# The embedding gate's weights: one casting load from f32 against a cast to DRAM and four bf16 loads

### What is the reference?

```python
x1 = layer_norm(DN_ALPHA * x + mix, ln1_g, ln1_b)
ff = jnp.square(jax.nn.relu(x1 @ w_up + b_up)) @ w_down + b_down      # 1024x4096, 4096x1024
ple = jax.nn.sigmoid(x1 @ w_ple_gate + b_ple_gate) * (p @ w_ple)      # gate 1024x1024, p has 256 columns
x2 = layer_norm(DN_ALPHA * x1 + ff + ple, ln2_g, ln2_b)
```

### What does the change do?

The load of `w_pg` by GpSimd, which waited for the eighth of the 32 tiles of hidden columns in block 0, is gone. GpSimd's queue casts `w_pg` into DRAM (two pieces of 512 rows) behind the load of `Wout`. SyncE's queue loads `Wpg` from there in four quarters, each behind one of the first groups; the loads of the next block's tokens and of `bpg` move by a place or two.

```diff
-    casts = [("w_up", 1024, 4096, 128), ("w_down", 4096, 1024, 256)]
+    casts = [("w_up", 1024, 4096, 128), ("w_down", 4096, 1024, 256), ("w_pg", 1024, 1024, 512)]
@@ SyncE, after the first two load_group() and bdn
+            def load_pg(i):
+
+                if i == 0:
+                    sp.wait_ge(cast_pg, 32)
+                sp.dma_start(out=Wpg[:, 2 * i:2 * i + 2, :], in_=wsc["w_pg"][256 * i:256 * i + 256, :].rearrange("(a p) n -> p a n", p=128)).then_inc(ld_wpg, 16)
+            load_x(1, 0)
+            load_pg(0)
@@ SyncE, in the loop over groups, behind load_group()
-                    if bi == 0 and 1 <= cg <= 4:
-                        load_x(1, cg - 1)
-                    elif bi == 0 and cg == 5:
+                    if bi == 0 and cg in (0, 2, 3):
+                        load_x(1, {0: 1, 2: 2, 3: 3}[cg])
+                    elif bi == 0 and cg in (1, 4, 5):
+                        load_pg({1: 1, 4: 2, 5: 3}[cg])
+                    elif bi == 0 and cg == 6:
                         sp.dma_start(out=bpg, in_=dr["bc_bpg"]).then_inc(ld_bpg, 16)
@@ GpSimd's queue
             load(Wout, "w_out", 0, ld_wout)
+            cast("w_pg", 0, 2, cast_pg)
             g.wait_ge(pe_done, at("pe", "Gs"))
             load(Wple, "w_ple", 0, ld_wple)
@@
             load_p(0)
-            g.wait_ge(pe_done, at("pe", "up", 0, 7, 0))
-            load(Wpg, "w_pg", 0, ld_wpg)
@@ TensorE, before the first branch
-                    t.wait_ge(ld_wpg, 16)
+                    t.wait_ge(ld_wpg, 64)
```

More of the change, by code:

```diff
@@ L342, in build @@
         ld_p = sem("ld_p")
-        cast_up, cast_down = sem("cast_up"), sem("cast_down")
+        cast_up, cast_down, cast_pg = sem("cast_up"), sem("cast_down"), sem("cast_pg")
         ring_full = [sem(f"ring_full{i}") for i in range(NRING)]
```

### Where does the old version spend its time?

One profiled execution on the slowest core, in us unless ns is written; L12 is line 12 of the kernel. 1 busy time (PEld: TensorE's weight loads), 2 busy tenths in 40 slices (PEclk: granted clock), 3 DMA queues, 4 the chain that ended last, 5 costly groups with the idle time before them and its releaser, 6 DMA issues.

```text
span 1089.7 us, 17937 instructions; the slowest of 8 cores (1076.4 to 1089.7 us)
## 1 busy us (share of the span) xinstructions
PE 968.2 (89%) x5746; PEld 490.1 (45%) x5746; DVE 687.1 (63%) x1125; ACT 309.8 (28%) x461; POOL 111.1 (10%) x178
## 2 busy tenths in 40 slices
PE   1579957789999999887999999999999999999991
PEld 0245534356445446532444444444443446764440
DVE  6387888793555567552783596844878755931458
ACT  3345654444532213232100233001330003530000
POOL 2003470000000020000000010100101001000003
PEclk9789977899999999897999999999999999999996
DMA  9998998503719092387343367233581434553202
GB/s 112 163 118 98 115 116 106 91 21 65 125 36 175 39 118 38 106 162 211 121 155 109 108 205 246 79 116 88 173 282 51 129 104 126 173 177 116 78 30 80
DMA packets 99105, 129.65 MB, mean 119 GB/s; under 512 B 7555, under 2 KB 89350, under 8 KB 98502
## 3 DMA queue, kind: packets, MB, share of 16 engines
q1 hardware_dynamic: 80438, 91.72, 27.0%
q0 software_dynamic: 18576, 36.78, 26.6%
HBM read 154.38 MB, written 25.55 MB: 165 GB/s over the span
## 4 chain that ended last, share of the span: by engine, by line
PE 78%; DMA 9%; DVE 7%; issue 3%; ACT 2%; POOL 1%; DVEq 0%; SPq 0%; ACTq 0%; POOLq 0%
PE psa L1421 52%; PE psb L1421 24%; DMA xJ<-xT 3%; DMA ring<-sc_w_up 3%; DMA Wu<-w_in 2%; DVE strm L589 1%; DVE psa L598 1%; DVE vb L589 1%; PE psa L1745 1%; DMA o_y<-strm 1%; PE psb L1456 1%; ACT CAp L1197 1%; DVE lst L614 1%; DVE strm L598 1%; DMA strm<-x_tok 1%
## 5 line engine op out<-in xcount | busy, mean ns | idle before, releaser
L1421 PE MATMUL psa<-x1T,ring 128*128 128x512 bf16 (+1 forms) x1280 | 232.3, 342 | 13.9 <-DMA ring<-sc_w_up 13.3
L1421 PE MATMUL psb<-ring,hid 128*128 128x512 bf16 x1024 | 229.4, 379 | 0.0
L1421 PEld LDWEIGHTS psa<-x1T,ring 128*128 128x128 bf16 x1280 | 121.9, 98 | 123.9 <-issue 26.3
L1421 PEld LDWEIGHTS psb<-ring,hid 128*128 128x128 bf16 x1024 | 99.2, 98 | 118.7 <-issue 1.7
L589 DVE TENSOR_TENSOR hid<-rl 128x512 bf16<-128x512 f32 (+1 forms) x160 | 93.8, 587 | 88.3 <-ACT rl L1200 85.6
L1200 ACT ACTIVATE rl<-psa,cst 128x512 f32<-128x512 f32 (+1 forms) x160 | 96.7, 605 | 153.4 <-PE psa L1421 147.7
L1200 ACT ACTIVATE pgt<-pgt 128x512 f32<-128x512 f32 (+1 forms) x34 | 21.4, 629 | 310.9 <-DVE pgt L589 310.9
L1200 ACT ACTIVATE sig<-psa,bhalf 128x512 f32<-128x512 f32 (+1 forms) x100 | 60.2, 605 | 137.0 <-PE psa L1421 126.7
L589 DVE TENSOR_TENSOR pgt<-psa,bpg 128x512 f32<-128x512 f32 (+1 forms) x34 | 23.5, 690 | 92.8 <-PE psa L1421 92.3
L1421 PE MATMUL psa<-xJ,Wub 128*128 128x512 bf16 (+1 forms) x160 | 38.0, 404 | 34.5 <-DMA xJ<-xT 34.5
L1421 PE MATMUL psa<-xJ,Wgb 128*128 128x512 bf16 (+1 forms) x320 | 63.7, 343 | 3.2 <-DVE vb L589 3.2
(11 more groups left out here) (195 smaller groups left out, 1165.7 us busy)
## 6 DMA issues: line engine op xcount, KB each, us to landing
ring<-sc_w_up SPq DMA_DIRECT2D x128, 256.0 KB, 4.5
ring<-sc_w_down SPq DMA_DIRECT2D x128, 256.0 KB, 3.7
sc_w_up<-w_up POOLq DMA_DIRECT2D x8, 1024.0 KB, 25.9
sc_w_down<-w_down POOLq DMA_DIRECT2D x16, 512.0 KB, 12.3
strm<-x_tok SPq DMA_DIRECT2D x16, 512.0 KB, 8.3
o_y<-strm SPq DMA_DIRECT2D x16, 512.0 KB, 5.6
xJ<-xT POOLq DMA_DIRECT2D x3, 1024.0 KB, 30.0
Wgb<-w_in POOLq DMA_DIRECT2D x2, 1024.0 KB, 25.8
```

What stands on the lines that cost most here:

```text
L1421: return t.matmul(out, lhsT=lhsT, rhs=rhs, start=start, stop=stop, **kw)
```

### How fast was the old version?

| what | value |
|---|---|
| time, median of 3 runs | 1093.29 us (1090.62 to 1096.05) |
| profiled execution, its own time | 1091.22 us |
| its span (core 1, the slowest) | 1089.7 us |
| spans of the 8 cores | 1076.4 to 1089.7 us |
| PE busy | 968.2 us (89% of the span) |
| chain that ended last | PE 78%, DMA 9%, DVE 7% |
| landing of `Wpg<-w_pg` (2 MB as bf16, one issue) | 27.7 us |
| landing of `sc_w_up<-w_up` (1 MB each, median) | 25.9 us |
| landing of `ring<-sc_w_up` (256 KB each, median) | 4.5 us |
| first use of `Wpg` by PE | 557.07 us |

### Did it help?

Faster: a run takes 0.82% less time than it did.

| what | before | after |
|---|---|---|
| time, median of 21 runs each | 1094.72 us | 1086.14 us (lowest 1081.03) |
| ratio | | 0.9918, 95% interval 0.9903 to 0.9933 |
| span of the profiled execution, slowest core | 1089.7 us | 1091.4 us |
| spans of the 8 cores, profiled execution | 1076.4 to 1089.7 us | 1065.7 to 1091.4 us |

The change makes the kernel about 9 us faster. One execution before (1191.80 us) and two after (1141.10 and 1243.81 us) were disturbed, and the ratio leaves them out. The profiled execution after took 1093.03 us, well above the median, so its span can't be set against the one of before. What can be compared is the length of stages inside it, on all eight cores. The stages are marked by three events: the first issue of the token loads of block 0 (x), the first 'up' matmul, and the first w_out matmul behind the 'up' phase.

What follows compares the result with a forecast made beforehand. Weight arrival was taken to bound TensorE in block 0's first 'up' phase: 17.5 us lost, less 2.3 and 0.8, leaves 14.4; less 1 to 2 for short ring waits, net 13 us faster, 1080 us, range 1073 to 1089.

Steps and rivals of the forecast that it cites:

- The main cause of the gain: First 'up' phase, block 0: Wpg's f32 load (4 MB read) covers the stretch where TensorE lacks weights; about 17.5 us lost.
- a later stretch of the kernel before: Window 640:660: 269 GB/s moved with PE busy 20.00 of 20, so about 220 GB/s in the 'up' phase fits.
- a gain of 14.4 us: First 'up' phase, block 0: 17.5 us lost, less 2.3 for the slow start and 0.8 for an early ring wait.
- 1 to 2 for short ring waits: First 'up' phase, block 0: allowance of 1 to 2 us for short ring waits behind the new quarters.
- what is saved reaches the end: After the first 'up' phase: all later work is PE-bound, so the saving reaches the end; net 13 us faster.
- The step that failed: Software queue ahead of the w_down casts: two casts expected nearly free, as 360:380 shows a DMA share of 0.01.
- The forecast way to a slower time: Casts delay Wple and w_down casts, ring groups some 3 us late in eight groups: 1100 us; slower by over 0.5%: 0.05.

### Why was the prediction right, and where it was short?

The forecast was 1080 us, 13 us below 1093 us; measured was a median of 1086.14 us, or 8.6 us below the 1094.72 us that the kernel before took over the same number of runs.

**The main cause of the gain, as forecast.** The 2 MB tile (as bf16) of gate weights used to be loaded in one casting DMA (4 MB read) in the first 'up' phase of the feed-forward, exactly when TensorE needs a fresh 1 MB group of w_up every 6.9 us. TensorE waited 10.3 us for the ring there (median of the cores). With bf16 quarters behind the groups it waits 1.7 us, and the phase takes 59.2 instead of 71.1 us. The forecast read from a later stretch of the kernel before that 269 GB/s can be moved with TensorE busy 20.00 of 20 us, so that four smaller loads beside the ring would not starve it; the trace after shows the same in the phase itself, with 235 GB/s in 494:514 of core 3. The forecast for the phase was a gain of 14.4 us less 1 to 2 for short ring waits; with the early cast out of the way it gained 13.1 us (71.1 to 58.0), as it stands 11.9. The 14.4 us were read on core 1, whose phase took 74.1 us, where the median core took 71.1 us; the same sum on the median core gives about 11.4 us (an estimate, 14.4 less the difference), so the agreement of the size is in part luck. The forecast also held that what is saved reaches the end, as later work is bound by TensorE: from the first w_out matmul behind the phase to the end the median core took 561.0 us before and 562.2 us after.

**Both halves of the change carry it.** With the f32 load only cut into quarters the kernel took 1083.62 us, with half the bytes in one burst 1080.02 us, with both and a well-placed cast 1071.83 us, against 1091.01 us for the kernel before beside them. The ratios are 0.9934 (0.9901 to 0.9967), 0.99 (0.9869 to 0.9931) and 0.9832 (0.9796 to 0.9868), so each half helps by itself, and which helps more isn't shown. The load with half the bytes also no longer casts, and these two were not separated.

**The step that failed: the two casts were taken to be nearly free.** The reason given was that they join GpSimd's queue ahead of the w_down casts, while the window 360:380 us of core 1 before shows a DMA share of 0.01. They cost 5.8 us in the median and 10.2 us on the worst core, in the stretch from the token loads' issue to the 'up' phase. The quiet stretch is real, but the casts start before it. On core 3 they are issued at 329.84 us, right behind the 2 MB load of Wout, and the DMA share at 340:350 was 1.06 already before the change. Into that busy stretch fall the four token loads of block 0. Their landing was at most 16.8 us on any core and became up to 36.0 us. On core 3 before, VectorE took the first tile 15.9 us after its issue and another each 5.2 us; the first had landed after 9.3 us, so it had 6.6 us of slack. After, it landed after 25.4 us: VectorE waited 9.8 us for it and TensorE 6.8 us for VectorE. Three of the eight cores lost nothing in this stretch; VectorE's waits for the tiles were at most 4.6 us in total there. Adding only the cast to the kernel before brought the same loss in this stretch (116.9 to 124.2 us), though in the time of the whole kernel, 1094.92 us against 1091.01 us, it isn't clear of the noise (ratio 1.005, 0.9996 to 1.0103). Holding the cast until those tiles are in took it away (116.9 us), and brought the kernel to 0.9832 of before (0.9796 to 0.9868) instead of 0.9918. So the forecast looked only at what the cast could delay in its own queue, Wple and the w_down casts, and not at the token loads that SyncE's queue has in flight at the same time. The Trainium skill, "DMA: Bandwidth & Descriptors", section "Issuing engines are not separate DMA queues", says that transfers issued from different engines run on the same 16 DMA engines and interleave; the trace agrees, with a cast on GpSimd's queue that takes token loads on SyncE's queue from 13.0 to 31.6 us (median landing, core 3).

**The forecast way to a slower time did not come.** It was that the casts hold up Wple and the w_down casts and that the quarters push the ring groups late, to 1100 us. Wple landed only after 43.0 us on core 3 instead of 23.4, and nothing waited for it there, nor did TensorE wait for a w_down group; the quarters left ring waits of 0.7 us in the median once the cast was moved. What is left of ring waits after the change, up to 4.3 us on a core, comes mostly as one wait behind 68 or 70 matmuls, which is in the third group of 32. It was smaller with the cast held (at most 2.5 us in all), but what sets it was not isolated.

### What carries over to other kernels?

A DMA added "in a quiet stretch" has to be held there by a wait. Here, with none, it was issued 0.9 us behind the last load of its queue, 30 us ahead of the quiet stretch, and was in flight while the token loads were. Before it is called free, look at every queue's loads in flight from its issue to its landing, and at when their users first ask for them. Where a large load disturbs a steady weight stream, both fewer bytes and smaller pieces between the stream's own groups can help: here 11.0 and 7.4 us, and 19.2 us with both.

### What did the runs show of the hardware that was not expected?

The transfer that came late was not the one that lost time. Counted from issue, the cast's two 1 MB pieces look much slower in company: on core 3 they landed 26.5 and 35.3 us after issue next to Wout and the token loads, and 11.1 and 14.8 us in the stretch behind them.

```profile
DMA to landing us min/median/max: 26.5/30.9/35.3
```

```profile
DMA to landing us min/median/max: 11.1/12.9/14.8
```

But they are issued 0.9 us behind Wout on the same queue, and Wout itself lands 17.8 us after its issue. From Wout's landing to the landing of the second piece it was 19.0 us on core 3, and 10.1 to 19.6 us on the eight cores (median 17.5); with the cast held, from its first issue to its last landing it was 15.0 to 19.4 us (median 17.7). So the longer landing is accounted for by the wait behind Wout, and no slowdown of the cast itself is shown; whether its first packets moved before Wout had landed was not read. The token loads on the other queue, which were issued 9 us behind the casts, are those that took 31.6 instead of 13.0 us (median, core 3).

The lines below give each queue's packets, MB and share of the 16 engines in 320:440 of core 3, after and with the cast held:

```profile
q0 software_dynamic: 1664, 8.91, 61.6%
q1 hardware_dynamic: 864, 3.15, 9.1%
```

```profile
q0 software_dynamic: 1664, 8.91, 47.1%
q1 hardware_dynamic: 864, 3.15, 8.3%
```

Packets and bytes are the same, and in company the packets of the software queue held the engines for 61.6% instead of 47.1% of 120 us. On the cores with the whole cast inside the window (six on each side) the shares are 46.0 to 62.4% after (median 60.0) and 47.1 to 55.7% with the cast held (median 53.7). The two ranges overlap, so whether a packet takes longer in company, and why, stays open.
